# Attention with five weight buffers: logits issued four segments ahead instead of three

**Trace summary.** The page is one execution under the profiler, slowest core; times in us unless marked ns, Lnnn a source line. Parts: engine busy times, 40 slices in busy tenths (PEclk is TensorE's granted clock), DMA queues, the critical chain, the costliest instruction groups (busy, mean ns, idle before and its releaser), DMA issues.

```text
span 3085.2 us, 53053 instructions
## 1 busy us (share of the span) xinstructions
PE 2934.1 (95%) x20016; PEld 2766.4 (90%) x20016; DVE 1576.5 (51%) x2260; ACT 959.4 (31%) x1929; POOL 1283.5 (42%) x1036
## 2 busy tenths in 40 slices
PE   9999998999999999997999999997889999999997
PEld 8999988899999999986787877785879999999997
DVE  6656567832322212375777777778683232221224
ACT  3333421311001001024777777777231100110111
POOL 5222212143333333315676667675314343333334
PEclk9999999999999999998999999999999999999998
DMA  3111110244334444313445444444001111111111
GB/s 109 43 42 42 35 42 28 82 133 153 129 128 150 129 136 143 106 58 91 123 135 144 127 133 127 126 133 129 28 28 48 48 43 46 48 48 41 48 53 72
DMA packets 381283, 270.51 MB, mean 88 GB/s; under 512 B 12484, under 2 KB 376721, under 8 KB 379092
## 3 DMA queue, kind: packets, MB, share of 16 engines
q1 hardware_dynamic: 372052, 264.08, 28.4%
q10 hardware_dynamic: 9088, 4.52, 0.5%
HBM read 244.76 MB, written 82.51 MB: 106 GB/s over the span
## 4 chain that ended last, share of the span: by engine, by line
PE 82%; DVE 9%; ACT 4%; issue 2%; POOL 2%; DMA 1%; SPq 1%; DVEq 0%; ACTq 0%; POOLq 0%
PE bank L1847 61%; PE bank L2025 6%; PE bank L2099 2%; PE bank L2040 2%; PE bank L2119 2%; PE bank L1870 1%; POOL E L816 1%; PE bank L2089 1%; DVE L L1578 1%; DVE R L1735 1%; DVE E L1568 1%; ACT L L1075 1%; ACT E L1065 1%; PE bank L2132 1%; PE bank L2077 1%
## 5 line engine op out<-in xcount | busy, mean ns | idle before, releaser
L719 POOL TENSOR_TENSOR WH<-RAW,zero 128x1024 fp32r<-128x1024 f32 (+1 forms) x170 | 318.0, 1870 | 1446.4 <-PE bank L1847 1367.5
L1847 PE MATMUL bank<-XH,WH 128*128 128x352 f32 x2688 | 880.1, 327 | 13.5 <-DVE XL L1747 7.5
L1847 PE MATMUL bank<-XH,WL 128*128 128x352 f32 x2688 | 867.2, 323 | 0.0
L1847 PE MATMUL bank<-XL,WH 128*128 128x352 f32 x2688 | 867.0, 323 | 0.0
L1847 PEld LDWEIGHTS bank<-XH,WH 128*128 128x128 f32 x2688 | 509.2, 189 | 18.7 <-issue 14.0
L1847 PEld LDWEIGHTS bank<-XH,WL 128*128 128x128 f32 x2688 | 510.2, 190 | 0.5
L1847 PEld LDWEIGHTS bank<-XL,WH 128*128 128x128 f32 x2688 | 508.3, 189 | 0.0
L1847 PE MATMUL bank<-HH,WH 128*128 128x352 f32 x1344 | 436.9, 325 | 11.0 <-DVE R L1680 8.3
L1786 DVE TENSOR_TENSOR HF<-SG,bank 128x352 f32<-128x352 f32 x132 | 68.6, 521 | 721.1 <-PE bank L1847 713.0
L1847 PE MATMUL bank<-HH,WL 128*128 128x352 f32 x1344 | 434.6, 323 | 0.0
L1847 PE MATMUL bank<-HL,WH 128*128 128x352 f32 x1344 | 434.4, 323 | 0.0
(11 more groups left out here) (288 smaller groups left out, 4385.0 us busy)
## 6 DMA issues: line engine op xcount, KB each, us to landing
k_by_sample<-in_cache_k_dram SPq DMA_DIRECT2D x64, 512.0 KB, 4.8
v_by_sample<-in_cache_v_dram SPq DMA_DIRECT2D x64, 512.0 KB, 5.7
PK<-k_by_sample SPq DMA_DIRECT2D x128, 256.0 KB, 3.2
PV<-v_by_sample SPq DMA_DIRECT2D x128, 256.0 KB, 4.3
RAW<-in_ffn_w_gate_dram SPq DMA_DIRECT2D x44, 512.0 KB, 3.8
RAW<-in_ffn_w_up_dram SPq DMA_DIRECT2D x44, 512.0 KB, 3.8
RAW<-in_ffn_w_down_dram SPq DMA_DIRECT2D x32, 512.0 KB, 3.9
RAW<-in_ab_w_in_dram SPq DMA_DIRECT2D x24, 512.0 KB, 3.8
```

Of the source, the lines that this page charges most:

```text
L719: nc.gpsimd.tensor_tensor(WH[slot][:, 0:kb, :], RAW[slot][:, 0:kb, :], zero[:].to_broadcast([P, kb, P]), ALU.add).then_inc(w_split, 1)
L1847: last = t.matmul(to[:, 0:CW], w[slot][:, k, :], x[:, k, CH[c]], start=n == 0, stop=n == 3 * kb - 1)
```

**Starting point.**

| what | before |
|---|---|
| time, median of 3 runs (range) | 3085.17 us (3084.8 to 3085.32) |
| profiled execution: its time, span of the core | 3087.03 us, 3085.2 us |
| granted TensorE clock, whole span (share of full) | 0.978 |
| busy of the span: TensorE, VectorE, ScalarE, GpSimd | 95%, 51%, 31%, 42% |
| attention segments: weights turned (L2099), first to last start | 1441.5 to 2169.4 us |
| one product E times L on GpSimd (L816), mean | 1.11 us |
| longest such product in the chain of waits, 2085 to 2135 us | 2.17 us |
| suffix scan (L1578), mean of the 64 of 512 keys with a prompt carry | 1.493 us |

**Task.**

```python
def stick_breaking(q, k, v, bias, q_pos, k_pos):
    z = jnp.einsum('nqhd,nkhd->nhqk', q, k) * (C_HEAD_DIM ** -0.5) + bias[None, :, None, None]
    mask = (k_pos[None, :] < q_pos[:, None])[None, None]
    log_beta = jax.nn.log_sigmoid(z)
    log_1m = jnp.where(mask, jax.nn.log_sigmoid(-z), 0.0)
    rest = lax.cumsum(log_1m, axis=3, reverse=True) - log_1m
    w = jnp.where(mask, jnp.exp(log_beta + rest), 0.0)
    return jnp.einsum('nhqk,nkhd->nqhd', w, v)
```

**Modification.** Segment G's logits and weights go to one of five buffers: the three E tiles and two halves of a tile that is idle meanwhile. For the first 210 segments that is the residual's last row of tiles, R[:, 7], which the attention writes only in the last pair; for the last 30 it is QF, the raw queries, no longer needed once the last pair's queries are stacked. L, WTS and the banks keep their number. TensorE issues the logits of `at + 4` (was `at + 3`); VectorE's logit and scan, ScalarE's exponentials and logarithm and GpSimd's product move one segment ahead likewise. The slots at which keys and queries are stacked move one earlier, and so do the next pair's first page turnings, where they come before the turning of VF's tokens.

```diff
-STACK_SLOTS = {13: ("q", 2), 16: ("k", 2), 22: ("k", 1), 23: ("q", 1), 27: ("k", 0), 28: ("q", 0)}
+STACK_SLOTS = {13: ("q", 2), 16: ("k", 2), 21: ("k", 1), 22: ("q", 1), 26: ("k", 0), 27: ("q", 0)}
-              23: ("page", 1, 0), 24: ("page", 1, 1), 25: ("vtok", 1, 2), 26: ("page", 1, 2), 27: ("page", 1, 3),
+              22: ("page", 1, 0), 23: ("page", 1, 1), 24: ("page", 1, 2), 25: ("page", 1, 3), 26: ("vtok", 1, 2),
+        def weights_of(G):
+            n, idle = G % 5, R[:, NPAIR - 1, :] if G < NSEG - PER_PAIR else QF
+            return E[n] if n < 3 else idle[:, 512 * (n - 3):512 * (n - 2)]
...
 # GpSimd
-                for at in range(-1, NSEG):
-                    G = at + 1
+                for at in range(-2, NSEG):
+                    G = at + 2
...
-                        nc.gpsimd.tensor_tensor(E[G % 3][:, 0:w], E[G % 3][:, 0:w], L[G % 3][:, 0:w],
-                                                ALU.mult).then_inc(w_ready, 1)
+                        e = weights_of(G)[:, 0:w]
+                        nc.gpsimd.tensor_tensor(e, e, L[G % 3][:, 0:w], ALU.mult).then_inc(w_ready, 1)
...
 # ScalarE
-                    if at and at + 1 < NSEG:
-                        decayed(at + 1)
+                    if at + 2 < NSEG:
+                        decayed(at + 2)
...
-                    if at + 3 < NSEG:
-                        softplus(at + 3)
+                    if at == 0:
+                        softplus(3)
+                    if at + 4 < NSEG:
+                        softplus(at + 4)
...
 # VectorE
-                    if G >= 3:
-                        dve.wait_ge(wt_tr, G - 2)
+                    if G >= 5:
+                        dve.wait_ge(wt_tr, G - 4)
+                    if G == NSEG - PER_PAIR + 3:
+                        dve.wait_ge(q_rest, 3 * NPAIR)
...
-                    if at + 3 < NSEG:
-                        logit(at + 3)
-                    if 0 <= at + 2 < NSEG:
-                        if seg_of(at + 2)[1] in "BCF":
-                            dve.wait_ge(s_ready, at + 2)
-                        suffix(at + 2)
+                    if at + 4 < NSEG:
+                        logit(at + 4)
+                    if 0 <= at + 3 < NSEG:
+                        if seg_of(at + 3)[1] in "BCF":
+                            dve.wait_ge(s_ready, at + 3)
+                        suffix(at + 3)
...
 # TensorE
-                    if at + 3 < NSEG:
-                        logits(at + 3)
+                    if at == 0:
+                        logits(3)
+                    if at + 4 < NSEG:
+                        logits(at + 4)
```

More of the change, by code:

```diff
@@ L795, in place_queries @@
                         pool.wait_ge(z_mm, seg_at(hp - 1, "C", 1, 0) + 1)
-                        pool.wait_ge(w_ready, seg_at(hp - 1, "C", 1, 0) + 1)
+                        pool.wait_ge(w_ready, PER_PAIR * (hp - 1) + 24 + 3)
                     for h in range(2):
@@ L1062, in softplus @@
                     w = keys_of(seg_of(G)[1], seg_of(G)[3])[1]
-                    e, l = E[G % 3][:, 0:w], L[G % 3][:, 0:w]
+                    e, l = weights_of(G)[:, 0:w], L[G % 3][:, 0:w]
                     act.wait_ge(zc, G + 1)
@@ L1558, in logit @@
                     w = keys_of(kind, i)[1]
-                    e, z = E[G % 3][:, 0:w], banks[G % 2][:, 0:w]
+                    e, z = weights_of(G)[:, 0:w], banks[G % 2][:, 0:w]
                     dve.wait_ge(z_mm, G + 1)
-                    if G >= 3:
-                        dve.wait_ge(wt_tr, G - 2)
+                    if G >= 5:
+                        dve.wait_ge(wt_tr, G - 4)
+                    if G == NSEG - PER_PAIR + 3:
+                        dve.wait_ge(q_rest, 3 * NPAIR)
                     if kind == "A":
@@ L1596, in attention_dve @@
                     pages_turned(0, n)
-                for at in range(-3, NSEG + 2):
-                    if at == -2:
+                for at in range(-4, NSEG + 2):
+                    if at == -3:
                         pages_turned(0, 2)
@@ L2098, in turn_weights @@
                     for x in range(w // P):
-                        last = t.transpose(banks[2 + G % 2][:, P * x:P * x + P], E[G % 3][:, P * x:P * x + P], ident[:])
+                        last = t.transpose(banks[2 + G % 2][:, P * x:P * x + P], weights_of(G)[:, P * x:P * x + P], ident[:])
                     last.then_inc(wt_tr, 1)
```

**Effect.** Run time went up by 0.52%.

The changed kernel takes 3101.51 us (median of 4 runs, 3098.21 to 3103.81) against 3084.99 us before: ratio 1.0052, 95% interval 1.004 to 1.0065. It is 16.5 us slower. The forecast was 3073 us.

What follows compares the result with a forecast made beforehand. TensorE was taken to pace the attention, leaving only its idle time to win, with VectorE limiting the last pair. Savings of 6 + 7 = 13 us from 3085 gave 3072 us; predicted 3073 us, range 3062 to 3084.

Steps and rivals of the forecast that it cites:

- nothing was added to the path: Whole attention path: two extra buffers lie in idle tiles, shifted stack and page slots keep their distances; no cost counted.
- gain that was forecast: TensorE's turning waits on GpSimd's product: 6 of 8.4 us in seven pairs, 7 of 17.5 us in the last; 13 us.
- the 7: Last pair: the loop spreads over three segments, VectorE packs closer; 7 of 17.5 us of waits for GpSimd's product saved.
- waits on the page copies (KTP): Seven pairs: these TensorE waits stay, as the one turning bank and VectorE's queue are untouched.
- strongest counter-case: Slots 22 to 25: four page turnings queue behind VectorE, KTP waits double, nothing saved: 3093 us; slower given 0.07.

**Why the prediction was wrong.**

**The main cause.** The change makes the kernel 16.5 us slower because the load of the next pair's third page of keys comes late in each of the seven pairs that overlap projections. Its slot tables turn pages 2 and 3 two slots earlier (24 and 25 instead of 26 and 27), while the stacking of keys that the load queues behind moves by one. Page 2 is wanted 4.8 us after page 0 instead of 10.1 us, and TensorE stands still for 3.1 to 3.9 us in each pair (23.3 us in seven). Both directions were run. With the two slot tables alone, without any longer lead, the kernel before became 16.1 us slower (3100.87 us); with the loads of pages 2 and 3 merely put ahead of the four copies that spread the stacked keys, the changed kernel went from 3101.5 to 3083.2 us.

**The step that failed.** The prediction said that nothing was added to the path, since the shifted stack and page slots keep their distances. They don't: the tokens' turning had stood between pages 1 and 2, and moving it behind page 3 took one more slot out of the distance from the stacking to page 2. The sync engine's queue, in which that load stands behind copies with a wait of their own, has no term in the prediction; it put the cost of the moved slots at nothing, and run alone they cost 16.1 us. The load went out at 1513.81 us, behind the copies of KSH and KSL that had waited for VectorE, though page 0's turning, which frees its buffer, had started at 1509.18 us. The Trainium skill's page "DMA: Bandwidth & Descriptors" says, in the section "Anatomy of one DMA — SWDGE (gpsimd) path", that a semaphore wait happens on the issuing sequencer before dispatch; that section is on GpSimd's path, and the trace here shows the same in the sync engine's queue.

**The half clock.** Behind each of the seven late pages TensorE's granted clock fell from 1.00 to 0.50. In the pair around 1510 us the two groups of work behind the wait took 1.2 us more than their like before it. The prediction had no such term. Over the seven pairs the mean granted clock is 0.98 and was 1.00, which is about 13 us of 674.6 at full clock (an estimate from rounded means). With the loads put first, the waits of 3.1 to 3.9 us are gone and the clock is 1.00 in all six windows from 1460 to 2060 us.

**The gain that was forecast is real, but its split was read wrongly.** The prediction counted 8.4 us of waits for GpSimd's product in the seven pairs and 17.5 in the last, and took 6 and 7 us of them as gain. It let the last pair begin at 2060 us; by the stores of each pair's value tokens it begins at about 2101, and the waits are 13.9 and 12.3 us. In the changed kernel they are 0.8 and 4.0 us. The last pair, from the last such store to the last turning of weights, went from 69.7 to 63.7 us: 6.0 us, near the 7. In the seven pairs the late load cost more than that.

**Why removing the late load gave no gain over the kernel before.** A second loss was hidden under the first. With the loads put first, TensorE waited 1.75 us in each pair at slot 24 for VectorE's copy out of the one turning bank, because a page turned at the end of slot 23 stands right in front of it: 1.75 x 7 = 12 us. About 5 of these 12 us are not new, as the kernel before waits 0.76 us a pair at the same place. The prediction had left the waits on the page copies (KTP) as they were; in front of a page's turning they went from 6.8 to 12.2 us over the seven pairs. Its strongest counter-case had them doubling, with a time of 3093 us: it had this place and not the late load. With the loads put first and the four pages turned at slots 21, 22, 23 and 25, so that none is turned at slot 24, the same longer lead took 3074.94 us, 10.7 us under the kernel before: by the trace 8.5 us in the seven pairs and 4.6 us in the last.

That time is close to the 3073 us of the forecast in part by luck: it belongs to another kernel, with two repairs that the prediction didn't have. The 8.5 us are no shorter idle time of TensorE either (35.2 us, before 34.9). From one instruction's start to the next, its steps into the turnings of weights took 18.3 us less than before (73.8 and 92.1 us) and those into the turnings of pages no less (75.2 and 74.9 us), so by the trace the gain came with the longer lead and not with the moved pages, and about half of it went to other waits.

**What stays open.** The changed kernel and that with the loads put first differ by 22.2 us over the seven pairs in the traces (674.6 and 652.4 us) and by 18.3 us in the timed medians; the traced runs were the slowest of four (3103.81 us) and the fastest of ten (3079.41 us). The half clock's share is an estimate and was not run by itself. The moved loads and the slots without 24 were not run with the lead of three segments, so that they alone would gain nothing is read from the trace and not from a run.

**What to carry to other kernels.**

When a pipeline is made deeper, every slot of a fixed table should move by the same amount as what it waits for, or what stands in between has to be reordered; and the distances to be checked include those through the DMA queue: from the event that frees a buffer, through all that stands ahead in that queue, to the landing. Equal distances may not be enough: with all five turnings one slot earlier, like the stacking, the late load was gone, but the time was 3086.47 us. A saved wait on the pacing engine is worth its length only if the next one in the same slot isn't right behind it; here one late load cost more than all the waits that the longer lead took away. If a change is slower and its aim was reached, undo its side moves one at a time before judging the idea.

**What the runs showed of the hardware that was not expected.**

TensorE's granted clock fell from 1.00 to 0.50 behind each of the changed kernel's seven waits of 3.1 to 3.9 us, though in the pair around 1510 us the engine had been busy for all of the 13 us up to the turning of page 1. The length of one wait doesn't settle it. In the kernel with the slot tables alone the clock fell behind six waits of 2.4 to 2.6 us (0.51 from 1514 to 1516 us) and stayed at 1.00 behind the seventh, of 2.49 us at 2088 us. In that with the loads put first it stayed at 1.00 behind six waits of 1.74 us and fell behind the seventh, of the same length (0.53 from 2073.5 to 2076 us). The changed kernel's rows for it, at window start and end, length, busy time by engine, granted clock and DMA:

```profile
1500.00:1513.00 13.00, 13.00 (x111) 11.47 (x110) 10.24 (x13) 11.84 (x28) 11.92 (x14) 1.00 0.69 195
```

```profile
1517.15:1521.30 4.15, 4.15 (x19) 4.01 (x20) 0.69 (x1) 0.56 (x2) 1.54 (x3) 0.59 0.23 69
```

The rows of the two exceptions, with the slot tables alone and with the loads put first:

```profile
2088.00:2094.00 6.00, 5.99 (x56) 5.65 (x60) 2.22 (x4) 2.27 (x7) 3.82 (x8) 1.00 0.16 47
```

```profile
2072.60:2078.00 5.40, 5.40 (x34) 5.04 (x35) 2.17 (x5) 2.50 (x8) 2.71 (x6) 0.68 0.39 103
```

The Trainium skill's page "TensorE: Matmul & The Clock Gate", section "Part 1: The HAM clock gate (the "warmup" mystery)", gives the two levels as 1.2 and 2.4 GHz and lets recent activity decide between them. The rows here agree: the clock stands at 0.50 or 1.00 of full speed, and it fell behind idle time.
